# Cached pages of 32 partitions by 4 KB in place of 128 partitions by 1 KB, in a hybrid decoder layer

**Profiler page.** The page is one execution under the profiler, slowest core; times in us unless marked ns, Lnnn a source line. Parts: engine busy times, 40 slices in busy tenths (PEclk is TensorE's granted clock), DMA queues, the critical chain, the costliest instruction groups (busy, mean ns, idle before and its releaser), DMA issues.

```text
span 2346.3 us, 48247 instructions
## 1 busy us (share of the span) xinstructions
PE 2280.7 (97%) x17570; PEld 2187.3 (93%) x17572; DVE 1796.3 (77%) x2551; ACT 1020.3 (43%) x1506; POOL 522.4 (22%) x550
## 2 busy tenths in 40 slices
PE   7999999999988999999999999999999999999998
PEld 6976999998758999899999999999999999999998
DVE  5688999997633458777777787777877888787997
ACT  6154344333542224444444444444444555454544
POOL 2324899750460012010010100101101011000000
PEclk9999999999999999999999999999999999999999
DMA  7414232322596443344444443444434587676743
GB/s 263 121 32 123 72 80 81 104 57 89 183 308 191 132 131 111 106 138 126 118 114 120 136 126 110 119 126 129 129 103 130 158 200 213 162 205 181 229 108 104
DMA packets 461905, 320.81 MB, mean 137 GB/s; under 512 B 23579, under 2 KB 436755, under 8 KB 461104
## 3 DMA queue, kind: packets, MB, share of 16 engines
q1 hardware_dynamic: 443472, 276.73, 41.0%
q0 software_dynamic: 18320, 42.60, 7.3%
HBM read 269.56 MB, written 50.54 MB: 136 GB/s over the span
## 4 chain that ended last, share of the span: by engine, by line
PE 79%; DVE 8%; issue 5%; POOL 3%; ACT 3%; DMA 1%; SPq 0%; DVEq 0%; POOLq 0%; ACTq 0%
PE ps L2506 18%; PE ps L2511 18%; PE ps L2514 18%; PE ps L2128 10%; PE ps L2143 5%; POOL y L782 3%; PE ps L2147 2%; PE ps L2417 1%; DVE wl L1900 1%; DVE opH L1917 1%; PE ps L2247 1%; PE ps L2391 1%; DVE wr L1893 1%; PE ps L2264 1%; PE ps L2437 1%
## 5 line engine op out<-in xcount | busy, mean ns | idle before, releaser
L1869 DVE TENSOR_TENSOR wp<-wr,wp 128x1024 fp32r<-128x1024 f32 x264 | 319.7, 1224 | 188.5 <-ACT wp L1168 186.3
L2128 PE MATMUL ps<-xs,whi 128*128 128x272 f32 (+1 forms) x2368 | 396.0, 289 | 6.5 <-DVE xs L1361 2.4
L2506 PE MATMUL ps<-opX,wp 128*128 128x272 f32 x2464 | 360.5, 289 | 4.9 <-ACT t L1195 4.1
L2511 PE MATMUL ps<-opX,wp 128*128 128x272 f32 x2464 | 360.0, 288 | 1.3 <-DVE opX L1845 1.3
L2514 PE MATMUL ps<-opX,wp 128*128 128x272 f32 x2464 | 359.6, 288 | 1.7 <-DVE wp L1869 1.7
L1168 ACT CAST wp<-wr 128x1024 fp32r<-128x1024 f32 x264 | 273.4, 1052 | 177.7 <-DVE wr L1862 136.6
L2128 PEld LDWEIGHTS ps<-xs,whi 128*128 128x128 f32 (+1 forms) x2368 | 334.6, 187 | 9.3 <-DVE xs L1361 2.9
L2506 PEld LDWEIGHTS ps<-opX,wp 128*128 128x128 f32 x2464 | 329.1, 188 | 5.6 <-ACT t L1195 4.7
L2511 PEld LDWEIGHTS ps<-opX,wp 128*128 128x128 f32 x2464 | 328.9, 188 | 1.8 <-DVE opX L1845 1.8
L2514 PEld LDWEIGHTS ps<-opX,wp 128*128 128x128 f32 x2464 | 328.2, 188 | 2.3 <-DVE wp L1869 2.1
L2128 PE MATMUL ps<-xs,wlo 128*128 128x272 f32 (+1 forms) x1184 | 244.8, 288 | 0.0
(11 more groups left out here) (346 smaller groups left out, 3443.7 us busy)
## 6 DMA issues: line engine op xcount, KB each, us to landing
wr<-in_w_gate SPq DMA_DIRECT2D x88, 512.0 KB, 4.7
wr<-in_w_up SPq DMA_DIRECT2D x88, 512.0 KB, 7.0
raw<-in_w_in SPq DMA_DIRECT2D x72, 512.0 KB, 3.8
wr<-in_w_down SPq DMA_DIRECT2D x96, 384.0 KB, 5.5
rawH<-hid_dram SPq DMA_DIRECT2D x21, 816.0 KB, 7.5
raw<-in_w_out SPq DMA_DIRECT2D x32, 512.0 KB, 5.3
xT_dram<-part POOLq DMA_DIRECT2D x24, 544.0 KB, 7.0
hid_dram<-hid SPq DMA_DIRECT2D x88, 136.0 KB, 1.8
```

The lines of the kernel that those rows point to most:

```text
L1869: ve.tensor_tensor(w[:, 1, :, :], src[:, :, :], w[:, 0, :, :].bitcast(F32), ALU.subtract).then_inc(s_wlo, 1)
L2128: ins = te.matmul(ps[0:cols, 2 * slot + half, 0:HALF], w[:, u.slot, t, 0:cols], x[:, k0 + t, HALF * half:HALF * half + HALF], start=(hf == ...
L2506: te.matmul(bank, whi_[:, t, :], op[:, 0, t, :], start=(i in (0, 1, 3) and t == 0), stop=False, skip_group_check=True)
L2511: te.matmul(bank, whi_[:, t, :], op[:, 1, t, :], start=False, stop=False, skip_group_check=True)
```

**Old kernel.**

- time, median of 3 runs: 2347.85 us (2346.51 to 2352.49)
- span of the profiled execution: 2346.3 us
- TensorE matmul busy: 2280.7 us, 97%
- VectorE busy: 1796.3 us, 77%
- ScalarE busy: 1020.3 us, 43%
- GpSimd busy: 522.4 us, 22%
- DMA: 320.81 MB, mean 137 GB/s

**Task.**

```python
def sample_attention(q, k_new, v_new, qi, ki_new, wi, cache_k, cache_v, cache_idx_k, page_table):
    ...
    sc = indexer_scores(qi, wi, ki_all)
    sc = jnp.where((jnp.arange(L)[None, :] <= qpos[:, None])[None], sc, -jnp.inf)
    _, idx = lax.top_k(sc, topk)
    ...
    k_sel = jnp.where(in_past[..., None, None], cache_k[phys, slot], _gather_rows(k_new, nidx))
    v_sel = jnp.where(in_past[..., None, None], cache_v[phys, slot], _gather_rows(v_new, nidx))
    return sparse_attend(q, k_sel, v_sel, valid)
```

**Patch.** A page goes to 32 partitions instead of 128: each partition receives four neighbouring slots (4 KB) instead of one slot (1 KB), and the four pages of a chunk are stacked on the four quarters of the partitions. The products read the same tiles as before; as their columns now stand for other keys, the bias of the chosen keys is read with a step of four.

```diff
+PROW = 32
...
                 for k in range(k0, k1):
-                    eng.dma_start(page_slot(n)[:, k, :],
-                                  (kc, vc)[v][bass.ds(numbers[g][n % 16][k - k0], 1), :, :].rearrange("a s d -> (a s) d")
-                                  ).then_inc(landed[n // 2 % PAIRS], 16)
+                    eng.dma_start(page_slot(n)[PROW * k:PROW * k + PROW, :, :],
+                                  (kc, vc)[v][bass.ds(numbers[g][n % 16][k - k0], 1), :, :].rearrange(
+                                      "a (r j) d -> (a r) j d", j=4)).then_inc(landed[n // 2 % PAIRS], 16)
...
-                    te.matmul(ps[:, c, 0:w], rowsel[r0:r0 + NS, g, :], biasS[r0:r0 + NS, c0:c0 + w], start=True,
+                    keys_bias = biasS[r0:r0 + NS, c0:c0 + w]
+                    if c < 4:
+                        keys_bias = keys_bias.rearrange("p (m j) -> p j m", j=4)
+                    te.matmul(ps[:, c, 0:w], rowsel[r0:r0 + NS, g, :], keys_bias, start=True,
                               stop=False, skip_group_check=True)
```

**After the run.** New time over old: 1.0052, so slower.

The changed kernel takes 2358.22 us (median of 5 runs, 2357.17 to 2370.05), the kernel before 2346.93 us beside it: a ratio of 1.0052, 95% interval 1.0039 to 1.0066. It is slower by some 11 us; the profiled executions' spans are 2355.6 and 2346.3 us, 9.3 us apart.

A forecast was written before the change was run, and what follows sets the result against it. The prediction took page transfers to bound the decode attention near its limit and TensorE everything after. A 2.5 us transfer gain against under 1 us for the bias gave about 2 us gained: 2346.0 us, range 2340.0 to 2354.0.

The forecast's parts named there:

- the place is bound by transfers: Decode attention, about 630 to 715 us: transfers close to their limit; only the second group's value products wait for pages, 3.8 us.
- The bound on the gain: Second group's value products and the first product after: pages landing sooner save at most 3.8 + 1.56 = 5.3 us, 0.23%.
- the term for what the transfers gain: Last 25 us of page transfers: removing three of four row descriptors frees a tenth, 2.5 us, about half of the stalls.
- The counter-case: Tail of page transfers: writing a quarter of the partitions halves the rate, some 18 us on TensorE, near 2366 us; chance 0.13.
- the argument against: Page transfers: the two queues write different halves of the partitions, so a clear loss was given only 0.13.
- the 1 us allowed: Eight bias products read with a step of four, 384 ns each: doubling adds 3.1 us, under 1 us expected.

**Why the prediction was wrong.**

The main cause: each page transfer now lands on 32 neighbouring partitions, and such transfers move fewer bytes in the same busy time. The windows view of 684 to 704 us (length, busy time and instructions of PE, PEld, DVE, ACT and POOL, granted clock, DMA share, GB/s) has the DMA engines fully busy in four kernels: the kernel before, the change, one with the 4 KB rows of a page on every fourth partition, and one with rows of 1 KB on 32 neighbouring partitions.

```profile
684.00:704.00 20.00, 16.99 (x162) 11.49 (x161) 7.95 (x16) 9.75 (x23) 13.32 (x26) 1.00 1.06 347
684.00:704.00 20.00, 18.05 (x147) 12.29 (x145) 8.83 (x18) 9.53 (x22) 12.07 (x25) 0.92 1.05 300
684.00:704.00 20.00, 18.05 (x151) 12.66 (x150) 9.41 (x17) 9.25 (x20) 14.17 (x28) 0.94 1.03 410
684.00:704.00 20.00, 10.19 (x61) 7.78 (x62) 4.42 (x7) 2.93 (x5) 11.94 (x22) 0.85 1.07 267
```

| | landing on all of the partition range | on 32 neighbours |
|---|---|---|
| rows of 1 KB | 347 GB/s (before) | 267 GB/s |
| rows of 4 KB | 410 GB/s (every fourth partition) | 300 GB/s (the change) |

The change makes two moves in this table. Longer rows raise the rate, 410/347 = 1.18; the narrow landing lowers it, 300/410 = 0.73; together 0.86. With the landing alone put right (32 rows of 4 KB on every fourth partition) the kernel took 2343.5 us, against 2358.2 us for the change and 2347.5 us for the kernel before: the landing place costs some 15 us by these times, and the longer rows would have gained 4. With the rows alone put back to 1 KB, still on 32 neighbouring partitions, it took 2368.5 us, slower than the change. In the profiled executions the output projection begins at 725.81 us with the change, at 713.46 us with every fourth partition and at 715.45 us before, which makes 12.4 and 2.0 us.

Point by point:

- That the place is bound by transfers, and only in the value products of the second group, was right. The waits for pages there grew by 6.6 us, from 3.8 to 10.4; the last value pages are there at 721.95 instead of 711.39 us, and the product after the stage begins 10.4 us later, which is the loss of 11 us within the scatter of the runs.
- The bound on the gain, 3.8 us of page waits and 1.56 us of a wait for a weight tile, was right in kind. With rows of 4 KB on every fourth partition the page waits are gone and the weight wait fell to 0.80 us; that kernel gained 4.0 us of the 5.3. Only 2.0 us of them stand in this place of its trace; the other 2 lie behind it, where the kernels do the same, and their cause is not known.
- The step that failed is the term for what the transfers gain, "if that frees even a tenth of the transfer time", 2.5 us. It counted the fewer rows and put the landing place at nothing. The freeing is real (18% more rate), but the landing place took 27% of the rate, more than that, and no row of the prediction priced a narrow landing. The kernel before has no clean one: its transfer of 32 rows onto 32 partitions at the start, the sample tokens (256 KB), took 12.3 us to land, but stood in the queue behind a transfer of 1 MB onto 128 partitions that took 12.6 us.
- The counter-case, that a quarter of the partitions slows the tail, was the true mechanism; it got a chance of 0.13 only, because the two queues write different halves, and it was sized by a halved rate (2366 us). The rate fell to 0.86 of what it was, not to 0.5, and the time rose to 2358. That two queues on two halves add up was the argument against; in part they do. At 579 to 585 us SyncE alone moves pages, in the changed kernel all onto the lower half of the partitions. It moved 208 GB/s there with the DMA engines full; the kernel with every fourth partition moved as much with a third of their time free (the windows view, the changed kernel first):

```profile
579.00:585.00 6.00, 5.11 (x29) 3.38 (x27) 5.79 (x18) 4.83 (x16) 0.00 (x0) 1.00 1.04 208
579.00:585.00 6.00, 5.11 (x29) 3.61 (x30) 5.72 (x20) 4.57 (x14) 0.00 (x0) 1.00 0.67 207
```

  Both queues of the change together moved 300 GB/s, more than 208 and far from twice that.
- The bias read with a step of four took 604 ns instead of 384 ns for a product of 512 columns. The prediction added up eight single products; but the five of a group run side by side, 0.41 us for all five before and 0.63 us after, so that the step costs about 0.2 us in each group, below the 1 us allowed. With only the bias read so, and the page transfers as before, the kernel took 2348.4 us against 2347.5 us (ratio 1.0004, 0.9994 to 1.0014). The rows are the kernel before and the change:

```profile
671.69 0.41 PE L2428 MATMUL ps<-biasS,rowsel 32*128 32x512 bf16 x5 [0.69 <-DVE xs L1797]
672.26 0.63 PE L2432 MATMUL ps<-biasS,rowsel 32*128 32x512 bf16 x5 [0.69 <-DVE xs L1798]
```

- A part of the loss is the clock: after TensorE had been busy for only 3.4 us of the ten up to 715 us, the granted clock was 0.68 on the mean of 715 to 725 us (part of that time at 1.2 GHz, part at 2.4 GHz), and the last 32 value products took 3.29 instead of 1.94 us. These 1.35 us stand on the path; they follow from the waits for pages.

The Trainium skill, "SBUF — State Buffer", section "Door 1: The DMA port swizzle", says that partitions 0 to 31, and 0 to 63 as well, reach only 8 of 16 ports, about 218 GB/s, and that the port follows from bits of the partition number. The 208 GB/s of SyncE alone on partitions 0 to 63 agree, and so does the rate of 410 GB/s for every fourth partition, which by that rule reach all ports. The sentence of the Trainium skill, same page, section "Can I just issue two DMAs to hit both halves?", that two transfers on two halves gain only 6% is not borne out by 300 against 208 GB/s. Counting ports does not give the 300 either: by the same rule the two queues of the change reach all ports between them, as every fourth partition does, and they moved 300 against 410 GB/s. So the runs show that the landing place makes the loss; by what means, they leave open.

**What to carry to other kernels.**

Longer rows are worth having where transfers are the limit, but fold the partitions so that each transfer is still spread over the whole range (every fourth partition, not a quarter), and pay for it in the order in which a small operand is read. When a change alters row length and landing at once, price both, and look for a row of each in the trace. An earlier delay ahead of a wait that ends later anyway costs nothing: where only the bias was read differently, 32 transposes at the start of the second group took 5.38 instead of 3.93 us at a lower granted clock (0.91 instead of 1.00), and these 1.45 us vanished in the wait for pages.

**What the runs showed of the hardware.**

Two queues whose transfers change between the lower and the upper half of the partitions moved 237 GB/s together, less than two queues that kept to one half each (300), with the DMA share over 1 in both; turning the order of one queue round changed nothing. DMA share is no measure of what is moved: 1.03 to 1.07 went with 237, 267, 300, 347 and 410 GB/s.

A bfloat16 operand of 512 columns cost TensorE 384 ns for a product (four of them side by side) when read in order, and as much when read in runs of 32 neighbouring elements; 604 ns with a step of 4 elements; and 1036 ns in the order of the kernel with every fourth partition, whose innermost step is 128 elements:

```profile
L2432 PE MATMUL ps<-biasS,rowsel x10: 191/1036/1037, 632.6 to 675.1; 32*128 32x512 bf16 x8, 32*128 32x32 bf16 x2
```
